# A hybrid decoder layer on one core: the order of the high and low input products within a weight slab

## The chip, the cores and the metric

The kernel runs on one NeuronCore of a Trainium2 chip. The metric is the device time of one execution in microseconds (us), as the median of repeated runs. Beside it there is one profiled execution, with a trace of every instruction on the engines: PE (TensorE, matrix products), PEld (its weight loads), DVE (VectorE), ACT (ScalarE), POOL (GpSimd) and SP (SyncE, which here issues loads).

## The reference

One decoding step of one layer, in float32, for 256 prompt tokens, 8 sample tokens and 16 meta tokens, with model width 2048 and feed-forward width 5632:

```python
hp = half_ffn(hp, ffn1_norm[l], ffn1_w_in[l], ffn1_w_out[l])
gq, gk, gv, gr, gad, sq, sk, sv, ga, gb = in_projection(hp, mix_norm[l], w_in[l])
...
gla_b = gla_branch_out(jnp.concatenate([o_meta, o_real], axis=1), gr, gla_out_norm[l], w_gla_o[l])
swa_b = swa_prompt(sq, sk, sv, swa_sinks[l]).astype(hp.dtype) @ w_swa_o[l]
hp = hp + merge(gla_b, swa_b, ga, gb, gate_bias[l], w_out[l])
...
hp = half_ffn(hp, ffn2_norm[l], ffn2_w_in[l], ffn2_w_out[l])
```

where `half_ffn(h)` is `h + 0.5 * ((silu(a) * b) @ w_out)` with `a, b` the two halves of `rmsnorm(h) @ w_in`. The same is done for the sample tokens with their caches. Nearly all of the arithmetic is products of the tokens with weight matrices that are each used once.

## The kernel before

**Tokens and precision.** All tokens stand side by side as columns: `TA` = 280 of them, or `TR` = 264 without the meta tokens. The model width lies on the partitions in `KD` = 16 tiles of 128. A product in float32 is made of three products in a rounded format: a value is split into a high part and the rest, a low part, and the kernel adds high weights by high inputs, high weights by low inputs, and low weights by high inputs. So each input exists as a pair of buffers (`x_hi`, `x_lo` and `y_hi`, `y_lo`), and each weight slab as `w_hi` and `w_lo`.

**Slabs.** The weights come in slabs of 128 output rows. SP loads a slab into `raw` (L344), ACT rounds it into `w_hi` (L547), DVE writes the remainder into `w_lo` (L893), and PE multiplies it; two buffers alternate. `slab` (L1349) waits until the PSUM bank is free and calls `product` (L1330), which issues all products of a slab into one bank: 48 for 16 tiles, or 33 for the 11 tiles of the second matrix of a feed-forward. `product` first waits for `hi_split`, then per tile `k` issues the high input (L1338) and the low input (L1339) with the same `w_hi` tile, then waits for `lo_split` and issues the low weights (L1344).

**Waits for input tiles.** Where a slab is the first to read an input that DVE and ACT are still making, `product` is given a function `ready`, called ahead of tile `k`, that waits for this tile's low part:

- `tiles_of_norm` (L1362): the first slab of the first feed-forward, of the input projection (L1394) and of the second feed-forward. It waits for `xlo_done`, which DVE counts up in `tile_lo` (L898).
- L1383: the first slab with the second matrix. A feed-forward goes in `CH` = 4 chunks: 11 pairs of slabs with the first matrix, each pair giving one tile of 128 hidden values (DVE L916 to L925, ACT L574 for the high part, DVE L929 for the low part), then 16 slabs of 11 tiles with the second matrix. The wait is for `slo_done`. With two feed-forwards there are eight such chunk boundaries.
- L1634: the first branch slab of the merge, on `olo_done` (DVE L1234). A branch slab (`branches`, L1626) is two products of 8 tiles each.
- L1645: the first slab of the output projection, on `mlo_done` (DVE L1282), whose tiles go in the order 4 to 15, then 0 to 3.

In the second feed-forward the roles of the buffers are swapped: the normed input is in `y`, the hidden values are in `x`.

**Beside.** In seven of the eight gate slabs of the decoding part, `product` is also given `beside` (L1612), which puts one-column products (L1598) after every second tile.

The order of the work on each engine is written out by hand, and semaphores keep it. The engine programs of ACT, DVE, POOL and SP don't depend on the order of the products inside a slab.

Of the kernel before, what the change touches and what calls it, by code (L numbers as in the profile page):

```python
# [27 lines left out]
P = 128  # L28
# [37 lines left out]
def build_layer(nc, t):  # L66
    ctx = ExitStack()
    with ctx:
        def sb(name, shape, dt=F32):
            return ctx.enter_context(nc.sbuf_tensor(name, shape, dt))  # L70
# [9 lines left out]
        w_hi = sb("w_hi", [P, 2, ROW], F32R)  # L80
# [1248 lines left out]
        def _(pe):  # L1329
            def product(out, b, ks, x, T, n, ready=None, beside=None):  # L1330


                pe.wait_ge(hi_split, n + 1)
                for k in ks:
                    if ready is not None:
                        ready(k)
                    w = w_hi[:, b, k * P:(k + 1) * P]
                    pe.matmul(out, w, x[0][:, k, 0:T], start=(k == ks[0]), stop=False)  # L1338
                    pe.matmul(out, w, x[1][:, k, 0:T], start=False, stop=False)  # L1339
                    if beside is not None:  # L1340
                        beside(k)
                pe.wait_ge(lo_split, n + 1)
                for k in ks:
                    last = pe.matmul(out, w_lo[:, b, k * P:(k + 1) * P], x[0][:, k, 0:T], start=False, stop=(k == ks[-1]))  # L1344
                    if beside is not None and k != ks[-1]:
                        beside(len(ks) + k)
                return last

            def slab(half, b, kt, x, T, ready=None, first=False, beside=None):  # L1349
                if not first:  # L1350
                    pe.wait_ge(bank_free, 2 * half + b - 1)
                product(bank[b][:, 0:T], b, range(kt), x, T, 2 * half + b, ready, beside).then_inc(slab_done, 1)
# [36 lines left out]
            x = (x_hi, x_lo)  # L1389
# [69 lines left out]
            for u in range(8):  # L1459
                T = TR if u < 2 else TA  # L1460
# [13 lines left out]
            for e in range(24):  # L1474
# [8 lines left out]
                if e == 3:  # L1483
# [3 lines left out]
                    for n in range(4):  # L1487
                        for c in range(4):
                            b, g = 2 * c + n // 2, n % 2
# [11 lines left out]
                if e == 6:  # L1501
# [5 lines left out]
                    for n in range(3):  # L1507
                        for c in range(4):
                            rows = slice(32 * c, 32 * c + 32)
                            if n < 2:  # L1510
                                last = pe.matmul(bank[2][rows, 0:256], pT_pad[:, 2 * c + n, :], v_win[:, 2 * c + n, :],
                                                 start=(n == 0), stop=False)
# [63 lines left out]
                if e >= 16:  # L1576
                    j, h = e - 16, (e - 16) // 2
                    cols = slice(j * P, j * P + P)
                    out = bank[2 + j % 2]
# [46 lines left out]
            def branches(half, b, ready=None):  # L1626
                n = 2 * half + b
                pe.wait_ge(bank_free, n - 1)
                product(bank[2 + b][:, 0:TR], b, range(8, 16), y, TR, n)
                product(bank[b][:, 0:TR], b, range(8), y, TR, n, ready).then_inc(slab_done, 1)  # L1630
# [118 lines left out]
```

## Time and profile before

| | |
|---|---|
| median of 3 runs | 2370.15 us (2370.07 to 2372.05) |
| the profiled execution's own time | 2371.81 us |
| its span, first to last instruction | 2370.1 us |
| PE busy | 2318.4 us (98%), 18266 products |
| PEld busy | 2282.0 us (96%), 18266 weight loads |
| DVE busy | 1312.9 us (55%) |
| ACT busy | 913.9 us (39%) |
| POOL busy | 184.2 us (8%) |
| DMA | 401.71 MB, mean 169 GB/s |
| mean granted clock of PE | 0.99 |

How to read it: busy time of PE is pipelined, so the length of one product (0.28 or 0.29 us) is longer than the distance from its start to the next one's start; that distance, the spacing, is what the time is made of. The granted clock is a share of PE's full clock of 2.4 GHz: 1.00 is 2.4 GHz, 0.50 is 1.2 GHz. In a timeline row, the bracket at the end is the engine's idle time ahead of the instruction and what ended it. A row with x16 merges neighbours of one line.

### The profile page before, as it was taken

Reading aid. Unit: us, or ns where it says so; the run is one execution under the profiler, and the core shown is the slowest. Engines: PE = TensorE matmul, PEld = TensorE weight load, DVE = VectorE, ACT = ScalarE, POOL = GpSimd, SP = SyncE. Lnnn points to the kernel's source line nnn. Section 1 sums busy time; section 2 is a strip of 40 time slices with the busy share of each in tenths; the row PEclk is TensorE's granted clock in tenths of the full one; section 3 lists DMA queues with packets and bytes.
Section 4 is the critical chain, followed back from the end, with each engine's and each line's share of the span. In section 5 each row is a group of like instructions: output and inputs, shape, how many; then the busy total and the mean of one; then the engine's idle time right before and its main releaser. Section 6 shows DMA issues by size and latency. Waiting matters only on the chain.

```text
span 2370.1 us, 44948 instructions
## 1 busy us (share of the span) xinstructions
PE 2318.4 (98%) x18266; PEld 2282.0 (96%) x18266; DVE 1312.9 (55%) x1477; ACT 913.9 (39%) x960; POOL 184.2 (8%) x220
## 2 busy tenths in 40 slices
PE   7999999999999999999998999999999999999997
PEld 6999999999999999888998999999999999999997
DVE  6554555555555655555654655655555555555554
ACT  4333333333333443444444533443333333333332
POOL 4000000000000510002000200210000000000015
PEclk9999999999999999999999999999999999999998
DMA  5445444544544444336345545445455455445444
GB/s 187 164 161 180 172 171 157 186 163 156 189 165 166 160 170 157 121 125 200 125 164 183 196 154 182 169 176 182 163 191 185 171 172 194 183 164 196 177 168 135
DMA packets 67870, 401.71 MB, mean 169 GB/s; under 512 B 8655, under 2 KB 12615, under 8 KB 32343
## 3 DMA queue, kind: packets, MB, share of 16 engines
q1 hardware_dynamic: 63047, 387.07, 46.3%
q0 software_dynamic: 3696, 11.65, 1.4%
q10 hardware_dynamic: 1056, 1.97, 0.3%
q8 instruction: 53, 0.87, 0.1%
q14 instruction: 18, 0.15, 0.0%
HBM read 391.38 MB, written 9.27 MB: 169 GB/s over the span
## 4 chain that ended last, share of the span: by engine, by line
PE 94%; DVE 3%; ACT 1%; issue 1%; POOL 1%; DMA 0%; DVEq 0%; SPq 0%; ACTq 0%; POOLq 0%
PE bank L1338 31%; PE bank L1344 30%; PE bank L1339 30%; DVE w_lo L893 1%; ACT w_hi L547 1%; PE bank L317 1%; DVE x_lo L898 0%; PE bank L1456 0%; POOL scratch L525 0%; PE bank L1598 0%; PE bank L1454 0%; DVE scratch L1246 0%; DVE hT L1324 0%; PE bank L1609 0%; PE bank L1433 0%
## 5 line engine op out<-in xcount | busy, mean ns | idle before, releaser
L547 ACT ACTIVATE w_hi<-raw 128x2048 fp32r<-128x2048 f32 (+1 forms) x404 | 705.5, 1746 | 1248.0 <-PE bank L1344 1198.2
L893 DVE TENSOR_TENSOR w_lo<-raw,w_hi 128x2048 fp32r<-128x2048 f32 (+1 forms) x404 | 845.0, 2091 | 478.3 <-ACT w_hi L547 478.3
L1338 PE MATMUL bank<-x_hi,w_hi 128*128 128x264 f32 (+1 forms) x3456 | 894.5, 293 | 16.3 <-DVE x_lo L898 11.6
L1339 PE MATMUL bank<-x_lo,w_hi 128*128 128x264 f32 (+1 forms) x3456 | 883.5, 289 | 0.0
L1338 PEld LDWEIGHTS bank<-x_hi,w_hi 128*128 128x128 f32 x3456 | 656.0, 190 | 30.9 <-issue 11.1
L1339 PEld LDWEIGHTS bank<-x_lo,w_hi 128*128 128x128 f32 x3456 | 656.4, 190 | 0.1
L1338 PE MATMUL bank<-y_hi,w_hi 128*128 128x264 f32 (+1 forms) x2368 | 598.0, 287 | 6.1 <-DVE y_lo L1234 5.6
L1339 PE MATMUL bank<-y_lo,w_hi 128*128 128x264 f32 (+1 forms) x2368 | 596.5, 287 | 0.0
L1344 PE MATMUL bank<-x_hi,w_lo 128*128 128x264 f32 (+1 forms) x3456 | 472.1, 288 | 0.0
L1338 PEld LDWEIGHTS bank<-y_hi,w_hi 128*128 128x128 f32 x2368 | 447.1, 189 | 7.5 <-DVE y_lo L1234 6.9
L1344 PEld LDWEIGHTS bank<-x_hi,w_lo 128*128 128x128 f32 x3456 | 449.2, 189 | 0.0
L1339 PEld LDWEIGHTS bank<-y_lo,w_hi 128*128 128x128 f32 x2368 | 447.8, 189 | 0.0
L1344 PE MATMUL bank<-y_hi,w_lo 128*128 128x264 f32 (+1 forms) x2368 | 322.6, 286 | 0.0
L1344 PEld LDWEIGHTS bank<-y_hi,w_lo 128*128 128x128 f32 x2368 | 303.2, 189 | 0.0
L417 POOL MEMSET scratch<- 128x280 f32 x4 | 1.3, 332 | 1563.7 <-issue 737.9
L947 DVE SCALAR_TENSOR_TENSOR hT<-bank,hT 128x280 f32 (+3 forms) x128 | 56.4, 441 | 116.8 <-PE bank L1344 116.6
L922 DVE TENSOR_TENSOR scratch<-bank,rstd 128x280 f32<-128x280 f32 (+1 forms) x88 | 38.8, 441 | 131.2 <-PE bank L1344 131.2
L916 DVE TENSOR_TENSOR scratch<-bank,rstd 128x280 f32<-128x280 f32 (+1 forms) x88 | 38.8, 441 | 120.5 <-PE bank L1344 120.5
L423 POOL TENSOR_TENSOR scratch<-scratch 128x264 f32<-128x264 f32 (+1 forms) x56 | 81.5, 1455 | 4.9
L421 POOL TENSOR_TENSOR scratch<-hT 128x264 f32 (+2 forms) x56 | 37.8, 675 | 125.0 <-DVE hT L1309 68.3
L984 DVE SCALAR_TENSOR_TENSOR proj<-bank,rstd 128x280 f32<-128x280 f32 (+1 forms) x28 | 12.3, 441 | 55.1 <-PE bank L1344 55.1
L925 DVE TENSOR_TENSOR scratch<-scratch 128x280 f32<-128x280 f32 (+1 forms) x88 | 38.9, 442 | 3.1
(272 smaller groups left out, 871.8 us busy)
## 6 DMA issues: line engine op xcount, KB each, us to landing
raw<-in_w_in SPq DMA_DIRECT2D x176, 1024.0 KB, 4.8
raw<-in_w_out SPq DMA_DIRECT2D x128, 704.0 KB, 4.1
raw<-in_w_proj SPq DMA_DIRECT2D x52, 1024.0 KB, 4.8
raw<-in_w_merge SPq DMA_DIRECT2D x32, 1024.0 KB, 4.8
raw<-in_w_o SPq DMA_DIRECT2D x16, 1024.0 KB, 4.8
scratch<-in_state_in POOLq DMA_DIRECT2D x8, 512.0 KB, 4.2
out_state_s<-scratch POOLq DMA_DIRECT2D x8, 512.0 KB, 5.4
hT<-in_xT SPq DMA_DIRECT2D x4, 560.0 KB, 7.3
```

The costliest lines, as they stand in the source:

```text
L317: last = pe.matmul(bank[BANKS[lev][tt]][:, h * P:h * P + P], a[:, h, s_cols], b[:, h, s_cols], start=True, stop=True)
L421: pool.tensor_tensor(sq[:, 0:T], h, h, ALU.mult).then_inc(sq_done, 1)
L423: pool.tensor_tensor(acc[:, 0:T], acc[:, 0:T], sq[:, 0:T], ALU.add).then_inc(acc_done, tiles)
L547: act.activation(w_hi[:, b, 0:kt * P], raw[:, b, 0:kt * P], ACT.Copy).then_inc(hi_split, 1)
L893: dve.tensor_tensor(w_lo[:, b, 0:kt * P], raw[:, b, 0:kt * P], w_hi[:, b, 0:kt * P].bitcast(F32), ALU.subtract).then_inc(lo_split, 1)
L916: dve.tensor_tensor(a_n[:, 0:T], bank[0][:, 0:T], rstd[:, 0:T], ALU.mult).then_inc(bank_free, 1)
L922: dve.tensor_tensor(b_n[:, 0:T], bank[1][:, 0:T], rstd[:, 0:T], ALU.mult).then_inc(bank_free, 1)
L925: dve.tensor_tensor(s32[:, 0:T], act_a[:, 0:T], b_n[:, 0:T], ALU.mult).then_inc(s_done, 1)
L947: dve.scalar_tensor_tensor(hT[:, m, 0:T], bank[b][:, 0:T], 0.5, hT[:, m, 0:T], ALU.mult, ALU.add).then_inc(bank_free, 1)
L1338: pe.matmul(out, w, x[0][:, k, 0:T], start=(k == ks[0]), stop=False)
L1339: pe.matmul(out, w, x[1][:, k, 0:T], start=False, stop=False)
L1344: last = pe.matmul(out, w_lo[:, b, k * P:(k + 1) * P], x[0][:, k, 0:T], start=False, stop=(k == ks[-1]))
```

## The change

In `product`, the loop over the tiles issues only the products of the high inputs; a second loop then issues those of the low inputs with the same `w_hi` tiles; the low weights follow as before. The call of `ready` stays in the first loop, and so does `beside`.

```diff
                 for k in ks:
                     if ready is not None:
                         ready(k)
-                    w = w_hi[:, b, k * P:(k + 1) * P]
-                    pe.matmul(out, w, x[0][:, k, 0:T], start=(k == ks[0]), stop=False)
-                    pe.matmul(out, w, x[1][:, k, 0:T], start=False, stop=False)
+                    pe.matmul(out, w_hi[:, b, k * P:(k + 1) * P], x[0][:, k, 0:T], start=(k == ks[0]), stop=False)
                     if beside is not None:
                         beside(k)
+                for k in ks:
+                    pe.matmul(out, w_hi[:, b, k * P:(k + 1) * P], x[1][:, k, 0:T], start=False, stop=False)
                 pe.wait_ge(lo_split, n + 1)
                 for k in ks:
                     last = pe.matmul(out, w_lo[:, b, k * P:(k + 1) * P], x[0][:, k, 0:T], start=False, stop=(k == ks[-1]))
```

What it does to PE's program, at the two kinds of places that matter most. (No instruction of DVE, ACT, POOL or SP is moved.) First, PE before, at a chunk boundary of the first feed-forward, the last three tiles of the first slab with the second matrix and the start of the next slab:

```order
L1338 MATMUL bank<-y_hi,w_hi 128x280 [waits slo_done]
L1339 MATMUL bank<-y_lo,w_hi 128x280
L1338 MATMUL bank<-y_hi,w_hi 128x280 [waits slo_done]
L1339 MATMUL bank<-y_lo,w_hi 128x280
L1338 MATMUL bank<-y_hi,w_hi 128x280 [waits slo_done]
L1339 MATMUL bank<-y_lo,w_hi 128x280
L1344 MATMUL bank<-y_hi,w_lo 128x280 [waits lo_split]
L1344 MATMUL bank<-y_hi,w_lo 128x280 x10
L1338 MATMUL bank<-y_hi,w_hi 128x280 [waits hi_split,bank_free]
```

And PE with the change, the same slab whole and the start of the next:

```order
L1337 MATMUL bank<-y_hi,w_hi 128x280 [waits slo_done,hi_split,bank_free]
L1337 MATMUL bank<-y_hi,w_hi 128x280 [waits slo_done] x10
L1341 MATMUL bank<-y_lo,w_hi 128x280 x11
L1344 MATMUL bank<-y_hi,w_lo 128x280 [waits lo_split]
L1344 MATMUL bank<-y_hi,w_lo 128x280 x10
L1337 MATMUL bank<-y_hi,w_hi 128x280 [waits hi_split,bank_free]
```

The wait for the last tile stood behind 20 products and stands now behind 10; the low inputs, which need no wait of their own, come after it.

Second, PE before, at the start of the output projection, its last three tiles and the start of the next slab:

```order
L1338 MATMUL bank<-x_hi,w_hi 128x264 [waits mlo_done]
L1339 MATMUL bank<-x_lo,w_hi 128x264
L1338 MATMUL bank<-x_hi,w_hi 128x264 [waits mlo_done]
L1339 MATMUL bank<-x_lo,w_hi 128x264
L1338 MATMUL bank<-x_hi,w_hi 128x264 [waits mlo_done]
L1339 MATMUL bank<-x_lo,w_hi 128x264
L1344 MATMUL bank<-x_hi,w_lo 128x264 [waits lo_split]
L1344 MATMUL bank<-x_hi,w_lo 128x264 x15
L1338 MATMUL bank<-x_hi,w_hi 128x264 [waits hi_split,bank_free]
```

And PE with the change, the same slab and the start of the next:

```order
L1337 MATMUL bank<-x_hi,w_hi 128x264 [waits mlo_done,hi_split,bank_free]
L1337 MATMUL bank<-x_hi,w_hi 128x264 [waits mlo_done] x15
L1341 MATMUL bank<-x_lo,w_hi 128x264 x16
L1344 MATMUL bank<-x_hi,w_lo 128x264 [waits lo_split]
L1344 MATMUL bank<-x_hi,w_lo 128x264 x15
L1337 MATMUL bank<-x_hi,w_hi 128x264 [waits hi_split,bank_free]
```

Behind the wait for the last tile stood 2 products and the 16 of the low weights; now 1, the 16 low inputs and the 16 of the low weights stand there.

## Rows read from the trace of the kernel before

**Rows 1.** The page's chain of waits by line, shares of the span.

```profile
PE bank L1338 31%; PE bank L1344 30%; PE bank L1339 30%; DVE w_lo L893 1%; ACT w_hi L547 1%; PE bank L317 1%; DVE x_lo L898 0%; PE bank L1456 0%; POOL scratch L525 0%; PE bank L1598 0%; PE bank L1454 0%; DVE scratch L1246 0%; DVE hT L1324 0%; PE bank L1609 0%; PE bank L1433 0%
```

**Rows 2.** The page's groups: weight loads of the products with the low inputs.

```profile
L1339 PEld LDWEIGHTS bank<-x_lo,w_hi 128*128 128x128 f32 x3456 | 656.4, 190 | 0.1
```

**Rows 3.** PE's timeline, first feed-forward (start us, length us), 280 columns.

```profile
304.23 0.29 PE L1338 MATMUL bank<-x_hi,w_hi 128*128 128x280 f32 x1
308.35 2.22 PE L1344 MATMUL bank<-x_hi,w_lo 128*128 128x280 f32 x16
310.41 0.29 PE L1338 MATMUL bank<-x_hi,w_hi 128*128 128x280 f32 x1
```

**Rows 4.** PE's timeline, second feed-forward, 264 columns, moving operand in y.

```profile
1645.38 0.28 PE L1338 MATMUL bank<-y_hi,w_hi 128*128 128x264 f32 x1
1649.29 2.10 PE L1344 MATMUL bank<-y_hi,w_lo 128*128 128x264 f32 x16
1651.22 0.28 PE L1338 MATMUL bank<-y_hi,w_hi 128*128 128x264 f32 x1
```

**Rows 5.** Timelines of PE and DVE, the first and the last of eight chunk boundaries.

```profile
162.23 0.29 PE L1338 MATMUL bank<-y_hi,w_hi 128*128 128x280 f32 x1
...
163.87 0.45 DVE L929 TENSOR_TENSOR y_lo<-scratch,y_hi 128x280 fp32r<-128x280 f32 x1 [0.50 <-ACT y_hi L574]
...
164.81 0.29 PE L1338 MATMUL bank<-y_hi,w_hi 128*128 128x280 f32 x1
...
2287.87 0.28 PE L1338 MATMUL bank<-x_hi,w_hi 128*128 128x264 f32 x1
...
2289.46 0.43 DVE L929 TENSOR_TENSOR x_lo<-scratch,x_hi 128x264 fp32r<-128x264 f32 x1 [0.49 <-ACT x_hi L574]
```

**Rows 6.** Timelines of DVE and PE, the first slab of the kernel.

```profile
12.88 9.74 DVE L898 SCALAR_TENSOR_TENSOR x_lo<-hT,gains,x_hi 128x280 fp32r<-128x280 f32 x12
...
22.93 0.43 PE L1338 MATMUL bank<-x_hi,w_hi 128*128 128x280 f32 x1
...
23.40 3.62 PE L1344 MATMUL bank<-x_hi,w_lo 128*128 128x280 f32 x16
```

**Rows 7.** Timelines of PE and DVE, the first slab of the input projection.

```profile
841.48 0.28 PE L1338 MATMUL bank<-x_hi,w_hi 128*128 128x264 f32 x1
...
843.54 0.62 DVE L898 SCALAR_TENSOR_TENSOR x_lo<-hT,gains,x_hi 128x280 fp32r<-128x280 f32 x1 [0.60 <-ACT x_hi L550]
```

**Rows 8.** The same two, the first slab of the second feed-forward.

```profile
1579.98 0.28 PE L1338 MATMUL bank<-y_hi,w_hi 128*128 128x264 f32 x1
...
1581.19 0.59 DVE L898 SCALAR_TENSOR_TENSOR y_lo<-hT,gains,y_hi 128x264 fp32r<-128x264 f32 x1 [0.58 <-ACT y_hi L550]
```

**Rows 9.** Timelines of PE and DVE, the first slab of the output projection.

```profile
1484.46 0.33 PE L1338 MATMUL bank<-x_hi,w_hi 128*128 128x264 f32 x1
...
1489.21 0.43 DVE L1282 TENSOR_TENSOR x_lo<-proj,x_hi 128x264 fp32r<-128x264 f32 x1 [0.49 <-ACT x_hi L861]
...
1489.70 0.39 PE L1338 MATMUL bank<-x_hi,w_hi 128*128 128x264 f32 x1 [1.03 <-DVE x_lo L1282]
1489.93 0.28 PE L1339 MATMUL bank<-x_lo,w_hi 128*128 128x264 f32 x1
```

**Rows 10.** PE's timeline, the first branch slab of the merge.

```profile
1369.64 0.59 PE L1338 MATMUL bank<-y_hi,w_hi 128*128 128x264 f32 x1 [0.71 <-DVE y_lo L1234]
...
1370.25 1.96 PE L1344 MATMUL bank<-y_hi,w_lo 128*128 128x264 f32 x8
```

**Rows 11.** Stretches: us, busy us (xcount) of PE, PEld, DVE, ACT, POOL; clock, DMA share, GB/s.

```profile
33.40:36.70 3.30, 0.73 (x4) 0.24 (x2) 2.82 (x3) 1.78 (x2) 2.63 (x8) 1.00 0.33 84
36.80:40.10 3.30, 2.88 (x12) 2.88 (x13) 2.26 (x5) 2.56 (x3) 0.00 (x0) 0.50 0.53 223
...
1364.60:1374.70 10.10, 7.48 (x29) 6.56 (x30) 4.33 (x10) 3.51 (x5) 3.15 (x4) 0.50 0.28 104
...
1487.40:1490.80 3.40, 2.37 (x20) 2.15 (x19) 1.65 (x5) 2.04 (x2) 0.34 (x1) 1.00 0.01 5
```

## The prediction

> **What bounds the kernel now.** Read the chain of waits first. Three lines of `product` carry it: the high inputs 31%, the low weights 30%, the low inputs 30% [rows 1]. So the end is set by the spacing of PE's products and by the few waits ahead of them, not by loads or by the splitting on ACT and DVE. The second view is PE's timeline in a steady slab, which gives the spacing of each kind [rows 3, 4]. The third is the timelines of PE and DVE side by side at the slabs that wait for input tiles [rows 5 to 10]: there the reader is to see how long before its use a tile's low part is finished, since that margin is what the change consumes. The last is the table of stretches, for the granted clock around pauses of PE [rows 11].
>
> All sums are against the profiled execution: its span is 2370.1 us, its own time 2371.81 us (1.7 us lie around the span), which is 1.66 us above the median of the runs, 2370.15 us. I add my differences to that median. A measurement of this kernel can tell about 0.2%, or 4.7 us, from no change.
>
> **The change: what stays.** Products, weight loads and bytes are the same in number. ACT, DVE, POOL and SP keep their programs, and the waits for `hi_split` and `lo_split` stay ahead of the same 32 (or 22) and 16 (or 11) products. Nothing is removed from the chain. The one-column products beside seven decoding slabs stand after every second product instead of every fourth; their state was already waited for ahead of the slab, so I cost them at nothing.
>
> **Moved: the waits for tiles.** `ready(k)` still stands ahead of the high input of tile k, though it waits for the low part, and only half as much work stands ahead of each later tile. Where PE is early, it now stops; behind the stopped product all the low inputs are queued that could have run.
>
> *Chunk boundaries, eight times.* The slab starts at 162.23 and tile 10 is reached at 164.81, after 20 products. Its low part is done at 163.87 + 0.45 = 164.32, so nobody waits [rows 5]. With the change tile 10 is reached after 10 products at 128.75 ns [rows 3]: 163.52. PE answers a finished tile 0.06 us later (1489.64 to 1489.70 [rows 9]), here at 164.38. That is a new wait of 0.86 us. The first product after a wait takes 0.23 us to the next one's start [rows 9] instead of 0.12: another 0.11. At the last boundary the start is 2287.87, ten products at 122.2 ns [rows 4] end at 2289.09, the tile is there at 2289.46 + 0.43 + 0.06 = 2289.95: 0.86 again [rows 5]. All eight have the same program, so 8 x 0.97 = **+7.8 us** (6.9 if the restart is hidden).
>
> *Input projection.* Start 841.48, 15 products end at 843.31, tile 15 is there at 843.54 + 0.62 + 0.06 = 844.22 [rows 7]: 0.91 + 0.11 = **+1.0 us**.
>
> *Second feed-forward.* Start 1579.98, 15 products end at 1581.81, the tile is there at 1581.19 + 0.59 + 0.06 = 1581.84 [rows 8]: **+0.1 us**, nearly hidden.
>
> *Output projection.* Here PE already waits 1.03 us for the last tile, until 1489.70 [rows 9]. It will wait until the same moment, but then 1 + 16 + 16 products are left where 2 + 16 were: 15 x 122.2 ns = **+1.8 us**.
>
> *Kernel start.* The last tile is done at 12.88 + 9.74 = 22.62, and PE reaches it at 22.93 with 2 + 16 products left [rows 6]; with the change 33. The low weights there take 3.62 us for 16, a spacing of some 0.22 us, against 2.22 us later [rows 3, 6]: the clock is at its low level until shortly before the slab ends. If it rises at the same moment, the 15 extra products run after that: 15 x 128.75 ns = **+1.9 us**; if it does not, 3.5 us.
>
> *Merge.* The last tile comes at 1369.64 with PE waiting [rows 10]; in a product of 8 tiles, 7 more are left behind it. The clock is granted at 0.50, 1.2 GHz, until 1374.7 [rows 11], and eight products take 1.96 us [rows 10], 0.22 us apart. So 0.85 us (at 122.2 ns, if the rise comes at the same moment) to 1.5 us; I take **+1.0 us**.
>
> **Added: a possible fall of the clock.** From 1484.46 to 1489.70 PE ran 31 products; now 16 are spread over those 5.2 us, so about 1.8 us of work, 35%. In the trace a stretch with 0.73 us of 3.30 busy (22%) was followed by one at 0.50, and one with 2.37 of 3.40 (70%) was not [rows 11]. The new stretch lies nearer the first. A fallen stretch ran 12 products in 3.30 us [rows 11] where 25.6 would fit at 128.75 ns: 1.75 us lost. Part may fall into the remaining wait, so **+1.5 us**, between 0 and 3.5 (two such stretches). The pauses of 0.97 us at the boundaries are as long as the one at 1489 that the clock survived; I cost their clock at nothing.
>
> **Moved: the spacing itself.** The low weights are the nearest row to the new order, 16 products with a new weight tile each and one moving buffer. With 280 columns there is no difference: 4.12 us for 32 products of alternating kind, 2.06 us for 16 low weights, 128.75 ns in both [rows 3]. With 264 columns from the y buffers it is 3.91 / 32 = 122.2 ns against 1.93 / 16 = 120.6 ns [rows 4]. 88 slabs of the second feed-forward and the 16 branch slabs of the merge read y: 104 x 32 = 3328 products, 1.6 ns each, **-5.2 us**. The rows are read to 0.01 us, and a part of the difference belongs to each slab's start, which stays; the ends are 0 and, if the 264-column slabs that read x gain a little too, -7.5.
>
> Is reuse of a weight tile lost? The trace has 3456 weight loads for the 3456 low inputs, with a mean of 190 ns [rows 2]: the second product of a pair already loads its weights again, and its pair runs no faster than low weights that are new every time [rows 3]. So I cost this at nothing. The Trainium skill, "TensorE: Matmul & The Clock Gate", part 2 (step by step), says that the load is a separate instruction because weights usually stay put, so that one load serves many products; that speaks for the old order. By that rule the low inputs would lose a free ride, and the sum would grow by 5824 loads as far as they show; this trace doesn't agree that there is one to lose.
>
> **Sum:** 7.8 + 1.0 + 0.1 + 1.8 + 1.9 + 1.0 + 1.5 - 5.2 = +9.9 us. The predicted median is 2370.15 + 9.9 = **2380.0 us**, slower by 0.4%. The lower ends (6.9, 1.0, 0, 1.8, 1.9, 0.85, 0, -7.5) give +5.0, the upper ones (7.8, 1.0, 0.1, 1.8, 3.5, 1.5, 3.5, 0) +19.2.
>
> **The rivals.**
> - *Waits appear, but the spacing stays as it is.* For it: 280 columns show no difference. Against it: rows 4. Then 9.9 + 5.2 = 15.1 us: 2385.3 us.
> - *Spacing gains everywhere what rows 4 show for y.* 11,648 products (5824 pairs) x 1.6 ns = 18.6 us instead of 5.2: 15.1 - 18.6 = -3.5, or 2366.6 us, no difference that can be told. Against it: rows 3.
> - *Faster.* The same mechanism turns the sign where all 11,648 products gain more than (15.1 + 4.7) / 11,648 = 1.7 ns. At 2.0 ns it is 15.1 - 23.3 = -8.2 us: 2362.0 us. No row shows so much.
> - *Weight reuse was real.* If the low inputs' loads came out into the open at 190 instead of 128 ns, 5824 x 62 ns = 361 us: 2731 us. Rows 2 and 3 speak against it. That the change does not do what it says is excluded by PE's order.
>
> **How the numbers follow.** The waits follow from one program and times that repeat, so I am sure of their sign. Forecast (waits, a gain of spacing in y): 0.62. Spacing unchanged: 0.22. Gain everywhere: 0.10. Faster: 0.04. Reuse: 0.02. Slower by over 4.7 us: 0.62 + 0.22 + 0.02 = 0.86; within: 0.10; faster: 0.04. The range takes in the forecast's lower end and the second case with a fallen clock for somewhat longer: 2375 to 2387 us, which leaves out about 2 in 10.
>
> **What would show it.** PE's list of waits should have eight new entries of some 0.9 us at the first product line with DVE's line 929 as the releaser, one like it at the input projection, and a longer one at the output projection, with the granted clock at 0.50 behind it if that step is right. In a steady slab of the second feed-forward the first 32 products should take about 3.86 us instead of 3.91. The prediction is wrong if the boundaries show no wait, or if the spacing of the 280-column slabs, which I leave alone, moves by more than 0.3 ns (7104 products: some 2 us).

## The result, and the profile after

The changed kernel takes 2378.57 us (median of 9 runs, 2374.53 to 2379.13); beside it the kernel before took 2370.35 us (median of 9, 2369.2 to 2372.05). The ratio is 1.0031, with a 95% interval of 1.0021 to 1.0042: slower by 8.2 us. A second measurement (run E8 below) gave 1.0028, 1.0017 to 1.0039, or 7.0 us. The profiled execution of the change took 2376.46 us (span 2374.7 us), 4.65 us more than the profiled one of before (2371.81 us). It lies below its own median, and that of before lies above its own; falls of the clock of this size are shown below.

The page of the changed kernel: busy time, and the chain of waits by line.

```profile
PE 2311.1 (97%) x18266; PEld 2272.3 (96%) x18266; DVE 1314.0 (55%) x1477; ACT 913.8 (38%) x960; POOL 181.0 (8%) x220
...
PE bank L1341 30%; PE bank L1344 30%; PE bank L1337 30%; DVE w_lo L893 1%; ACT w_hi L547 1%; PE bank L317 1%; DVE x_lo L898 1%; PE bank L1456 0%; POOL scratch L525 0%; PE bank L1598 0%; PE bank L1454 0%; DVE scratch L1246 0%; DVE hT L1324 0%; PE bank L1609 0%; DVE rstd L903 0%
```

The same number of products and loads, and the same three carriers of the chain as in [rows 1]: nothing else became the bound. PE's busy time fell by 7.3 us while the span grew by 4.6, so PE must stand idle more. Its list of waits (line waited at and releaser; us in all, times, longest) says where:

```profile
PE bank L1337 <- DVE x_lo L898: 15.9, 12, 10.2
...
PE bank L1337 <- DVE y_lo L1234: 7.1, 4, 4.0
...
PE bank L1337 <- DVE x_lo L929: 2.8, 4, 0.7
PE bank L1337 <- DVE y_lo L929: 2.8, 4, 0.7
...
PE bank L1337 <- DVE x_lo L1282: 2.3, 3, 1.5
```

The same list of the kernel before has these:

```profile
PE bank L1338 <- DVE x_lo L898: 11.6, 2, 10.2
PE bank L1338 <- DVE y_lo L1234: 5.6, 3, 3.3
...
PE bank L1338 <- DVE x_lo L1282: 1.0, 1, 1.0
...
PE bank L1400 <- DVE small_r L977: 0.2, 1, 0.2
```

The two rows with L929 are the eight chunk boundaries; before, that line was not in the list at all. L898 had 2 waits and has 12, L1234 had 3 and has 4, L1282 had 1 and has 3. PE's timeline shows each place (start, length, and in the bracket the idle time and its releaser):

```profile
21.89 1.44 PE L1337 MATMUL bank<-x_hi,w_hi 128*128 128x280 f32 x3 [0.34 <-DVE x_lo L898]
23.13 3.94 PE L1341 MATMUL bank<-x_lo,w_hi 128*128 128x280 f32 x16
26.86 2.82 PE L1344 MATMUL bank<-x_hi,w_lo 128*128 128x280 f32 x16
29.52 2.22 PE L1337 MATMUL bank<-x_hi,w_hi 128*128 128x280 f32 x16
...
163.60 1.45 PE L1337 MATMUL bank<-y_hi,w_hi 128*128 128x280 f32 x10
165.74 0.40 PE L1337 MATMUL bank<-y_hi,w_hi 128*128 128x280 f32 x1 [0.69 <-DVE y_lo L929]
165.98 1.58 PE L1341 MATMUL bank<-y_lo,w_hi 128*128 128x280 f32 x11
...
849.45 0.39 PE L1337 MATMUL bank<-x_hi,w_hi 128*128 128x264 f32 x1 [0.74 <-DVE x_lo L898]
...
1371.32 0.59 PE L1337 MATMUL bank<-y_hi,w_hi 128*128 128x264 f32 x1 [0.94 <-DVE y_lo L1234]
...
1486.02 0.73 PE L1337 MATMUL bank<-x_hi,w_hi 128*128 128x264 f32 x4
1487.10 0.75 PE L1337 MATMUL bank<-x_hi,w_hi 128*128 128x264 f32 x4 [0.35 <-DVE x_lo L1282]
1488.27 1.52 PE L1337 MATMUL bank<-x_hi,w_hi 128*128 128x264 f32 x7 [0.42 <-DVE x_lo L1282]
1491.30 0.39 PE L1337 MATMUL bank<-x_hi,w_hi 128*128 128x264 f32 x1 [1.51 <-DVE x_lo L1282]
1491.53 2.97 PE L1341 MATMUL bank<-x_lo,w_hi 128*128 128x264 f32 x16
1494.29 2.82 PE L1344 MATMUL bank<-x_hi,w_lo 128*128 128x264 f32 x16
1496.95 0.28 PE L1337 MATMUL bank<-x_hi,w_hi 128*128 128x264 f32 x1
...
1643.24 2.10 PE L1337 MATMUL bank<-y_hi,w_hi 128*128 128x264 f32 x16
1645.17 2.10 PE L1341 MATMUL bank<-y_lo,w_hi 128*128 128x264 f32 x16
1647.11 2.10 PE L1344 MATMUL bank<-y_hi,w_lo 128*128 128x264 f32 x16
1649.04 2.10 PE L1337 MATMUL bank<-y_hi,w_hi 128*128 128x264 f32 x16
```

Three readings. At the boundary ten products are issued, then PE waits for the eleventh tile. The bracket says 0.69 us, but a shown product ends later than the next one could start: the eleventh would have come 0.13 us after the tenth, and 163.60 + 10 x 0.129 = 164.89 against 165.74 is 0.85. In addition the product after a wait is 0.40 us long, and its successor starts 0.24 us behind it instead of 0.13; together 0.96. At the output projection the first slab stretches from 1486.02 to 1491.53 for its 16 high products, and the two rows behind it take 2.76 and 2.66 us for 16 products instead of 1.93. In the steady slab of the second feed-forward the 48 products take 5.80 us (1643.24 to 1649.04), where [rows 4] have 5.84. DVE's timeline at the boundary has the releaser, done at 165.24 + 0.45 = 165.69:

```profile
165.24 0.45 DVE L929 TENSOR_TENSOR y_lo<-scratch,y_hi 128x280 fp32r<-128x280 f32 x1 [0.51 <-ACT y_hi L574]
```

The table of stretches for PE's clock (length, busy us of PE, PEld, DVE, ACT and POOL, granted clock, DMA share, GB/s), of the changed kernel:

```profile
38.80:42.00 3.20, 2.10 (x16) 2.11 (x17) 2.19 (x5) 2.21 (x3) 0.00 (x0) 1.00 0.00 0
931.50:938.00 6.50, 4.22 (x44) 3.87 (x43) 3.41 (x5) 3.67 (x6) 0.70 (x2) 1.00 0.47 167
1485.90:1491.20 5.30, 2.98 (x18) 2.09 (x16) 4.71 (x7) 1.41 (x3) 0.33 (x1) 1.00 0.48 190
1492.50:1495.80 3.30, 3.30 (x17) 3.30 (x16) 2.29 (x1) 0.08 (x1) 0.00 (x0) 0.50 0.00 0
```

The last two rows are a new fall to 1.2 GHz: behind 5.3 us in which PE was shown busy for 2.98, spread over four pieces, came 3.3 us at 0.50. The first two rows are the opposite. In the profiled execution of before, the clock was at 0.50 from 36.8 to 40.1 [rows 11] and also here (kernel before, the same view):

```profile
931.10:937.80 6.70, 6.53 (x37) 6.52 (x38) 3.69 (x9) 1.83 (x10) 0.00 (x0) 0.50 0.46 159
```

In the profiled execution of the change neither fall happened. In that of run E8, the same program again, both did, for some 3.3 us each:

```profile
41.10:44.40 3.30, 3.30 (x16) 3.30 (x15) 2.69 (x3) 0.83 (x2) 0.00 (x0) 0.50 0.00 0
...
938.80:942.10 3.30, 3.30 (x15) 3.30 (x16) 2.31 (x9) 0.85 (x5) 0.00 (x0) 0.50 0.57 186
```

**Where the 4.65 us are.** I matched the 419 distances from one slab's first product to the next one's, after against before, and summed the differences by place (distances that differ by under 0.25 us, at slabs that wait for no tile of their own, by shape):

| place | forecast | after | E8 |
|---|---|---|---|
| kernel start | +1.9 | +2.6 | +2.3 |
| eight boundaries | +7.8 | +7.7 | +7.7 |
| input projection | +1.0 | +0.5 | +0.5 |
| second feed-forward's start | +0.1 | +0.1 | +0.1 |
| merge (+1.75, then -0.71) | +1.0 | +1.0 | +1.1 |
| output projection with its clock | +3.3 | +3.4 | +3.4 |
| spacing: y, 264 columns | -5.2 | -4.7 | -4.7 |
| spacing: x, 264 columns, 16 tiles | 0 | -2.6 | -2.5 |
| spacing: x, 264 columns, 11 tiles | 0 | +0.8 | +1.3 |
| spacing: 280 columns | 0 | +0.1 | +0.3 |
| falls of the clock near 37 and 931 | 0 | -4.3 | -1.5 |
| ends, rest | 0 | -0.1 | -0.6 |
| sum (of the unrounded values) | +9.9 | +4.7 | +7.5 |

The two executions of one program differ by 2.9 us, and 2.8 of these are the two falls. The 17 runs of the change on record lie in two groups with a gap between them, 4 from 2374.5 to 2376.5 and 13 from 2378.2 to 2379.3, which fits that size. The 4 have a mean granted clock of 0.992 or 0.993, the 13 of 0.990 or 0.991. That it is these two falls in every run is inferred, since the place of a fall is known only for the two profiled executions.

### The profile page after: what moved, and what is told of

Same layout as the page of the kernel before. It is cut to its first block, busy times and chain, and to the rows that moved or that the text cites. A ratio compares the mean times of both kernels' runs of the same rounds, so it can differ in the third digit from the quotient of the medians.

```text
span 2374.7 us, 44948 instructions
## 1 busy us (share of the span) xinstructions
PE 2311.1 (97%) x18266; PEld 2272.3 (96%) x18266; DVE 1314.0 (55%) x1477; ACT 913.8 (38%) x960; POOL 181.0 (8%) x220
## 4 chain that ended last, share of the span: by engine, by line
PE 94%; DVE 3%; ACT 1%; issue 1%; POOL 1%; DMA 0%; DVEq 0%; SPq 0%; ACTq 0%; POOLq 0%
PE bank L1341 30%; PE bank L1344 30%; PE bank L1337 30%; DVE w_lo L893 1%; ACT w_hi L547 1%; PE bank L317 1%; DVE x_lo L898 1%; PE bank L1456 0%; POOL scratch L525 0%; PE bank L1598 0%; PE bank L1454 0%; DVE scratch L1246 0%; DVE hT L1324 0%; PE bank L1609 0%; DVE rstd L903 0%
## 5 line engine op out<-in xcount | busy, mean ns | idle before, releaser
L1337 PE MATMUL bank<-x_hi,w_hi 128*128 128x264 f32 (+1 forms) x3456 | 496.6, 292 | 24.2 <-DVE x_lo L898 15.9
L1337 PEld LDWEIGHTS bank<-x_hi,w_hi 128*128 128x128 f32 x3456 | 454.4, 189 | 40.6 <-issue 11.1
L1341 PE MATMUL bank<-x_lo,w_hi 128*128 128x264 f32 (+1 forms) x3456 | 473.5, 288 | 0.0
L1341 PEld LDWEIGHTS bank<-x_lo,w_hi 128*128 128x128 f32 x3456 | 449.5, 189 | 0.0
L1337 PE MATMUL bank<-y_hi,w_hi 128*128 128x264 f32 (+1 forms) x2368 | 325.4, 287 | 10.3 <-DVE y_lo L1234 7.1
L1341 PE MATMUL bank<-y_lo,w_hi 128*128 128x264 f32 (+1 forms) x2368 | 322.3, 286 | 0.0
L1337 PEld LDWEIGHTS bank<-y_hi,w_hi 128*128 128x128 f32 x2368 | 305.0, 189 | 12.7 <-DVE y_lo L1234 8.2
L1341 PEld LDWEIGHTS bank<-y_lo,w_hi 128*128 128x128 f32 x2368 | 304.3, 189 | 0.0
```

Of the source, the lines that this page charges most:

```text
L1337: pe.matmul(out, w_hi[:, b, k * P:(k + 1) * P], x[0][:, k, 0:T], start=(k == ks[0]), stop=False)
L1341: pe.matmul(out, w_hi[:, b, k * P:(k + 1) * P], x[1][:, k, 0:T], start=False, stop=False)
```

## The experiments

The theory on trial has two parts with opposite signs: in the 13 slabs that wait for input tiles, grouping puts half of the work behind the last wait (a loss of some 13 to 15 us); in all others the new sequence of products runs closer together (a gain of 5 to 8 us). E1 and E2 separate them, E4 and E5 change what the waiting slabs do, and E3, E6, E7, E9 and E10 ask what in the sequence makes the spacing. Diffs are against the changed kernel where nothing else is said; "pairs" is before's order within a slab.

**E1: grouped only where no tile is waited for.**

```diff
-                for k in ks:
+                if ready is None:
+                    for k in ks:
...
+                else:
+                    for k in ks:
+                        ready(k)
+                        w = w_hi[:, b, k * P:(k + 1) * P]
+                        pe.matmul(out, w, x[0][:, k, 0:T], start=(k == ks[0]), stop=False)
+                        pe.matmul(out, w, x[1][:, k, 0:T], start=False, stop=False)
```

> High products first and low products after them only in the slabs that wait for no input tile; the 13 slabs that wait (kernel start, input projection, second feed-forward, 8 chunk boundaries, merge, output projection) keep high and low in turn. Theory (new waits cost some 15 us, the grouped order itself saves by its spacing): no new wait, only the gain of the spacing, 5 to 7 us less than before, about 2364 us, and the 264-column slabs that read y take 5.80 us instead of 5.85. Rival (the grouped order is itself the slower one, say by weight tiles that are loaded again): slower than before by about 8 us, 2378 us, with longer spacing in the steady slabs.

Measured: 2363.92 us against 2371.53; ratio 0.9969 (0.9957 to 0.9981), 7.6 us faster. In the profiled execution the spacing is worth -6.0 us by the same account as above, against +0.2 at the merge; the rest is the kernel start (-0.5, first two slabs together, though this slab's order is that of before) and a shorter fall near 931 (-1.5). So the spacing alone is a gain, and the part without waits is worth keeping.

**E2: grouped only in the 13 slabs that wait.** The condition is turned round.

```diff
-                for k in ks:
+                if ready is not None:
+                    for k in ks:
...
```

> The reverse: only the 13 slabs that wait for input tiles are grouped, all others keep high and low in turn. Theory: the full price of the waits without the gain, +7.7 us at the boundaries, +0.5 to 1 at the input projection, +1.8 at the output projection and up to 1.7 more if the clock falls there, 1.9 to 2.7 at the start, 1 at the merge: 13 to 16 us slower than before, 2383 to 2386 us, and with the first run's gain the two add up to the change. Rival (the waits are hidden later, or the order is the cause): within 3 us of before.

Measured: 2382.97 us; ratio 1.0055 (1.0041 to 1.0068), 11.4 us slower, below what was expected. By place: boundaries 0.95 to 0.97 each, start +2.65, input projection +0.5, second feed-forward's start +0.1, merge +0.6, output projection +3.3, which is 14.9, and the spacing of all other slabs is unchanged to 0.2 us in all. Most of the shortfall is the clock again: the profiled execution had neither of the falls near 37 and 931 (-4.25 us), and a shorter one at a decoding slab (-0.5). Of the five runs the one with before's mean granted clock, 0.990, took 2386.24 us, 14.7 above before. So the waits have the size they have in the change, and the two halves add up by place (14.9 - 6.0 + 0.2 = 9.1; the change 15.4 - 6.3 = 9.1), while the medians do not (11.4 - 7.6 = 3.8 against 7.0 to 8.2). The falls, which strike the profiled executions differently, have the size for that; for the medians this is inferred.

**E4: grouped everywhere, but each kind waits for its own part.** The high products wait for the high part of a tile (ACT's counters) and the low products for the low part.

```diff
                     if ready is not None:
-                        ready(k)
+                        ready[0](k)
...
                 for k in ks:
+                    if ready is not None:
+                        ready[1](k)
...
-                    slab(h1, 0, FC, s, T, ready=lambda k: pe.wait_ge(slo_done, f0 + c * FC + k + 1))
+                    slab(h1, 0, FC, s, T, ready=(lambda k: pe.wait_ge(shi_done, f0 + c * FC + k + 1),
+                                                  lambda k: pe.wait_ge(slo_done, f0 + c * FC + k + 1)))
...
```

> The change as it is, but the high products wait for the high part of a tile alone and the low products for the low part. Theory: the high part at a chunk boundary is done 0.48 us before the low part, so each of the eight waits shrinks from 0.86 us to about 0.4, together 3.9 us; at the input projection from 0.9 to 0.3; at the start nearly all of the 2 to 2.7 us goes, since the low products now follow the tiles; at the output projection and the merge 0.5 us each. Together some 7 us less than the change: 2370 to 2372 us, like before. Rival (the waits at the eight boundaries are not what costs): no more than 2 us less than the change.

Measured: 2369.97 us; ratio 0.9996 (0.9987 to 1.0005): level with before, some 8.6 us under the change. The timeline of E4 at a boundary and at the output projection, and the latter's stretch with two behind it:

```profile
162.94 1.45 PE L1337 MATMUL bank<-y_hi,w_hi 128*128 128x280 f32 x10
164.60 0.40 PE L1337 MATMUL bank<-y_hi,w_hi 128*128 128x280 f32 x1 [0.21 <-ACT y_hi L574]
...
1486.10 1.99 PE L1337 MATMUL bank<-x_hi,w_hi 128*128 128x264 f32 x15
1490.93 0.39 PE L1337 MATMUL bank<-x_hi,w_hi 128*128 128x264 f32 x1 [2.84 <-ACT x_hi L861]
```

```profile
1485.90:1491.20 5.30, 2.46 (x20) 2.25 (x20) 4.71 (x8) 1.41 (x3) 0.33 (x1) 1.00 0.56 198
1490.00:1494.00 4.00, 3.07 (x25) 3.07 (x26) 2.14 (x3) 2.23 (x2) 0.27 (x1) 1.00 0.00 0
1494.00:1497.50 3.50, 3.50 (x31) 3.50 (x30) 1.73 (x3) 2.24 (x2) 1.33 (x2) 1.00 0.39 82
```

At the boundary the wait has another releaser, ACT, and is shorter: a step of 0.47 to 0.51 us instead of 0.96. So about half of the change's cost there came from holding high products back for a low part that they don't read. At the output projection 15 products run at once and then PE pauses for 2.84 us, longer than any pause of the change there; yet the clock stays at 1.00, and the step is +1.4 instead of +3.4. So neither the longest pause nor the busy time tells the two apart: in the stretch from 1485.9 to 1491.2 E4 was shown busy for 2.46 us and kept its clock, the change for 2.98 and lost it. They differ in how the work lies: nearly in one piece here, in four pieces there. That this decides is not shown; E4 was profiled once.

**E5: grouped in slabs of 16 tiles without waits; where the last tiles come late, the low weights follow tile by tile.** The 8-tile products of the other branch slabs are grouped too. The kernel start, the second product of the first branch slab and the output projection's first slab drain in this way; boundaries, input projection and the 11-tile slabs keep pairs.

```diff
+                if ready is not None and drain:
+                    rest = []
+                    for i, k in enumerate(ks):
+                        ready(k)
...
+                        pe.matmul(out, w, x[0][:, k, 0:T], start=(i == 0), stop=False)
+                        pe.matmul(out, w, x[1][:, k, 0:T], start=False, stop=False)
+                        rest.append(k)
+                        if i == 3:
+                            pe.wait_ge(lo_split, n + 1)
+                        if i >= 3:
+                            for m in rest:
+                                last = pe.matmul(out, w_lo[:, b, m * P:(m + 1) * P], x[0][:, m, 0:T], start=False,
+                                                 stop=(m == ks[-1]))
+                            rest = []
+                    return last
...
```

> A version meant to beat both: grouped only in the 16-tile slabs that wait for nothing; high and low in turn in the slabs at the chunk boundaries, the input projection and the second feed-forward's start, and in the 11-tile slabs; and in the three slabs in which PE waits for tiles even before the change (kernel start, merge, output projection) the low-weight products of each tile follow as soon as the tile is there. Theory (waits are filled, spacing gain kept): the first run's 7.6 us, 1.4 us more from the 11-tile slabs with 264 columns (4.03 back to 4.01 us), 1.1 us at the output projection, 0.9 to 1.5 at the merge, about 1 at the start: some 11 to 12 us less than before, about 2359 us. Rival (the waits there are set by what comes after them): no more than 2 us less than the first run.

Measured: 2361.24 us against 2371.56; ratio 0.9962 (0.9947 to 0.9976). It is 10.3 us faster than before and beats both kernels, two microseconds short of what was expected. Against E1 it is 2.7 us faster, between the rival's 2 and the theory's 4. By place, against the profiled execution of before, the merge gave 0.7 us and the output projection 0.8; the first two slabs of the kernel gave 0.5, as in E1, which has no draining there; and keeping pairs in the 11-tile slabs avoided the 0.8 that E1 loses. The timeline shows where the rest stayed:

```profile
20.25 0.29 PE L1340 MATMUL bank<-x_lo,w_hi 128*128 128x280 f32 x1
20.38 0.28 PE L1346 MATMUL bank<-x_hi,w_lo 128*128 128x280 f32 x1
...
32.02 0.71 PE L1385 MATMUL bank<-scratch,ones 128*128 128x280 f32 x2 [2.55 <-DVE scratch L973]
...
1486.33 2.18 PE L1354 MATMUL bank<-x_hi,w_hi 128*128 128x264 f32 x16 [0.62 <-ACT w_hi L547]
```

At the start PE is some 4 us ahead, and then stands 2.55 us at the sum of squares, which DVE has not finished: a stall filled in one place is met again at the next thing that is late. The same happens behind the output projection, where PE now waits 0.62 us for ACT's rounding of the next slab.

**E3: high product of tile k, then low product of tile k + 8** (plain slabs only), so that neighbours never share a weight tile but the two kinds still alternate.

```diff
+                    for i, k in enumerate(kl):
+                        pe.matmul(out, w_hi[:, b, k * P:(k + 1) * P], x[0][:, k, 0:T], start=(i == 0), stop=False)
+                        m = kl[(i + len(kl) // 2) % len(kl)]
+                        pe.matmul(out, w_hi[:, b, m * P:(m + 1) * P], x[1][:, m, 0:T], start=False, stop=False)
```

> For the cause of the spacing: in the slabs that wait for nothing, the high product of tile k is followed by the low product of the tile half a slab further on, so each product has another weight tile than the one before it, but the moving buffers still alternate between high and low. If the spacing of before comes from loading one weight tile twice in a row, these slabs run like the grouped ones: 264 columns from y 120.8 ns, 5.80 us a slab, total about 2364 us. If it comes from alternating between two moving buffers, they run like before: 122 ns, 5.85 us a slab, total about 2370 us.

Measured: 2374.12 us; ratio 1.0010 (1.0001 to 1.0019). The slab times (table below) are before's within 7 ns, except the 11-tile slabs of 280 columns, which lose 27. So before's wider spacing is there without any weight tile loaded twice in a row. The Trainium skill, "TensorE: Matmul & The Clock Gate", Part 2 (step by step), says that decoupled loads let one load serve several products; in this kernel every product has its own load (18266 of each, before and after), and neither order of them shows a saving from a repeated tile.

**E6: before's order, the second product reading the high input too.** The low inputs are left out of all slabs. Diff against the kernel before:

```diff
-                    pe.matmul(out, w, x[1][:, k, 0:T], start=False, stop=False)
+                    pe.matmul(out, w, x[0][:, k, 0:T], start=False, stop=False)
```

> For the spacing: order and waits of the kernel before, but the second product of each pair reads the high inputs too (the low inputs are left out of the sum), so one weight tile is used twice in a row and the moving buffer never alternates. If alternating between two moving buffers is the cause, the 264-column 16-tile slabs fall to 5.80 us from 5.85 and 5.87. If it is the repeated weight tile, they stay.

Measured: 2373.05 us (one run; before 2371.56 beside it). The spacing did not move. The low weights of two neighbouring slabs start 5.85 us apart, as before:

```profile
1644.68 2.10 PE L1344 MATMUL bank<-y_hi,w_lo 128*128 128x264 f32 x16
...
1650.53 2.10 PE L1344 MATMUL bank<-y_hi,w_lo 128*128 128x264 f32 x16
```

So the alternation between two buffers is not the cause either.

**E7: blocks of four tiles, high then low** (plain slabs).

```diff
+                    for i in range(0, len(kl), 4):
+                        for k in kl[i:i + 4]:
+                            pe.matmul(out, w_hi[:, b, k * P:(k + 1) * P], x[0][:, k, 0:T], start=(k == ks[0]), stop=False)
...
+                        for k in kl[i:i + 4]:
+                            pe.matmul(out, w_hi[:, b, k * P:(k + 1) * P], x[1][:, k, 0:T], start=False, stop=False)
```

> Again the spacing: in the slabs that wait for nothing, blocks of four tiles, first their high inputs, then their low ones, so the buffer changes 8 times in a slab instead of 32. If each change of buffer costs, the 264-column slabs lie a quarter of the way from 5.80 to 5.85 us, about 5.81; if only the pairwise pattern is slow, at 5.80.

Measured: 2364.14 us (one run). The slabs of 16 tiles that read y have the full gain, those that read x a third of it (table below), which neither expectation gives.

**E8: the changed kernel again,** beside E5, E6 and E7 (no edit).

> The change itself once more, on the same chip as the others. The two parts measured alone add up to 3.8 us (7.6 less and 11.4 more), the change was measured at 8.2 us more. If the parts add up and the rest is where the clock happens to fall (at 36.7 and 931 us of the kernel before, 4.3 us together, not in the profiled run of the change), its runs lie between 4 and 9 us above before, in two or three groups. If the parts don't add up, all of its runs lie near 8 us above.

Measured: 2378.51 us against 2371.56; ratio 1.0028 (1.0017 to 1.0039). Its account is in the table of places. Its runs lie 4.4 to 7.8 us above before's median, in two groups, as the first of the two theories has it.

**E9: two passes over the tiles in order, the buffer changing with every product** (high of tile 0, low of tile 1, high of tile 2, ...; then the others; plain slabs).

```diff
+                    for turn in range(2):
+                        for i, k in enumerate(kl):
+                            pe.matmul(out, w_hi[:, b, k * P:(k + 1) * P], x[(i + turn) % 2][:, k, 0:T],
+                                      start=(turn == 0 and i == 0), stop=False)
```

> The staggered run, and the one whose low products read the high inputs, kept the spacing of before to the nanosecond, so neither the repeated weight tile nor the change of buffer makes it. What those orders have in common with before is how the tiles' places follow each other: an even one, an even one, an odd one, an odd one (264 columns are 1056 bytes, so neighbouring tiles of a buffer start half a 64-byte piece apart). Here the buffer changes at every product but the tile goes up by one each time, even and odd in turn. If the sequence of places is the cause, the 264-column 16-tile slabs take 5.80 us as grouped ones do; if it is something else in alternating, 5.85 and 5.87.

Measured: 2363.58 us against 2371.93 (one run each). The kinds alternate as before, and the spacing is that of the change: 5.80 us per slab, from x and from y. This confirms E6: what counts is which tile follows which. The expectation's premise on places holds for y alone, whose tiles lie 264 columns apart in the buffer; those of x lie 280 apart (L76), also where 264 columns of each are read. No run shows that pieces of 64 bytes play a part.

```profile
877.32 2.10 PE L1353 MATMUL bank<-x_hi,w_lo 128*128 128x264 f32 x16
883.12 2.10 PE L1353 MATMUL bank<-x_hi,w_lo 128*128 128x264 f32 x16
...
1644.23 2.10 PE L1353 MATMUL bank<-y_hi,w_lo 128*128 128x264 f32 x16
...
1650.03 2.10 PE L1353 MATMUL bank<-y_hi,w_lo 128*128 128x264 f32 x16
```

**E10: grouped like the change, but with the tiles in the order 0, 2, 1, 3, 4, 6, 5, 7 and so on** (plain slabs, the low weights in this order too).

```diff
+                    for i in range(0, len(kl) - 3, 4):
+                        kl[i + 1], kl[i + 2] = kl[i + 2], kl[i + 1]
```

> The counterpart: grouped by buffer, but the tiles go 0, 2, 1, 3, 4, 6, 5, 7 and so on, so even and odd places come in pairs. If the sequence of places is the cause, the 264-column slabs lose the gain, in all three groups: 5.85 us or more. If grouping by buffer is what helps, they stay at 5.80.

Measured: 2370.67 us against 2371.93 (one run each). The sequence alone undoes nearly all of the gain for y, although all is grouped by kind; for x it does not, against what was expected:

```profile
875.07 2.10 PE L1346 MATMUL bank<-x_hi,w_lo 128*128 128x264 f32 x16
880.87 2.10 PE L1346 MATMUL bank<-x_hi,w_lo 128*128 128x264 f32 x16
...
1648.41 2.11 PE L1346 MATMUL bank<-y_hi,w_lo 128*128 128x264 f32 x16
1654.26 2.11 PE L1346 MATMUL bank<-y_hi,w_lo 128*128 128x264 f32 x16
```

The spacing experiments in one table: median distance in ns between the first products of neighbouring slabs with no other work between them, worked out from each trace.

| slabs (products each) | before | change | E3 | E6 | E7 | E9 | E10 |
|---|---|---|---|---|---|---|---|
| 264 columns, y, 48 | 5847 | 5800 | 5847 | 5847 | 5800 | 5800 | 5840 |
| 264 columns, y, 24 | 2927 | 2900 | 2920 | 2927 | 2900 | 2900 | 2920 |
| 264 columns, x, 48 | 5867 | 5800 | 5867 | 5867 | 5847 | 5800 | 5800 |
| 264 columns, x, 33 | 4007 | 4030 | 4013 | 4007 | 4027 | 4028 | 4018 |
| 280 columns, x, 48 | 6180 | 6180 | 6180 | 6180 | 6167 | 6180 | 6200 |
| 280 columns, y, 33 | 4240 | 4240 | 4267 | 4240 | 4247 | 4240 | 4260 |

Settled: with 264 columns and 16 or 8 tiles, a sequence in which the tile moves on by one with every product runs at 120.8 ns per product over the whole slab (5800 / 48), and before's, which stays on a tile for two, at 121.8 (y) or 122.2 (x). Neither repeated weights (absent in E3, spacing as before) nor alternating buffers (absent in E6, spacing as before; present in E9, spacing as in the change) are needed for the wider spacing. Open: the rule behind it. The weight tile and the input tile advance together in every order, so the runs don't tell which of the two sequences matters. x and y answer differently to E7 and E10, and the 11-tile slabs go the other way. Nor is it a matter of neighbours alone: in the slabs of the output projection the 16 low weights, whose order the change leaves as it was, took 1.95 us before and 1.93 with it, a quarter of the gain there.

## Why the prediction was right, and where its terms were off

The forecast was 2380.0 us, the measurement 2378.57 us (E8: 2378.51), slower as forecast. It was right by the mechanism named: the waits cost more than the spacing gives back. Term by term, by the table of places:

- **Boundaries: right.** Eight of 0.96 us, 7.7 in all for a forecast of 7.8. The signs named in advance came: eight entries with DVE's line 929 as the releaser. The list shows 0.7 us for each rather than 0.9, since a shown product includes a tail that the forecast's distance from start to start leaves out. That the clock survives these pauses also held: no fall follows any of them.
- **Output projection: right in both halves, the clock by luck.** 1.8 for the late products and 1.5 for the clock make 3.3; 3.4 was measured, 3.3 and 3.4 in E2 and E8. That the clock half is a separate thing is shown by E4: the high part that it waits for is there 0.4 us earlier in the slab, the clock stays, and 1.4 is left. But the reason given for the fall does not hold. The 35% were counted by spacing, the 22% and 70% of [rows 11] by shown busy time; by shown busy time the new stretch has 2.98 of 5.30 us, 56%, nearer the case that did not fall, and E4's 2.46 of 5.30, 46%, did not fall either. What makes the clock fall there stays open.
- **Merge: right** (+1.0). It is a step of +1.75 and a return of -0.71 in the next slab, which starts later and so runs less of its length ahead of the clock's rise; the forecast has the net.
- **Kernel start: too small,** 1.9 against 2.6 and 2.3. The step was "if it rises at the same moment". It rose later: the 16 low inputs from 23.13 take 3.73 us, all at the slow spacing, and of the low weights behind them, 16 in 2.66 us, a part too. The first record of the clock in the trace, at 1.00, stands at 26.5 us before, at 28.1 with the change and at 27.4 in E8; about half of the delay, 0.8 and 0.4 us, is lost at half the clock, and this roughly makes up the difference (an estimate). Whether the change itself delays the rise is not shown: in seven executions with before's order in this slab (before, E1, E3, E6, E7, E9, E10) it lies anywhere from 23.8 to 27.8, and the end of the second slab moves by 0.95 us with it. In E5, where PE has more to do from the beginning, it lies at 16.5, and the spacing is already 0.13 us at 20.25. The upper end of that term, 3.5, covered it (15 x 0.22 us is 3.3).
- **Input projection: too large,** 1.0 against 0.5. The step itself is 0.98, but before waited at L1400 right behind the slab (0.2 us in its list), which the later PE no longer does: from L1360 to L1400 it takes 0.26 us instead of 0.80. The forecast looked at the slab and not at what is late next. The 0.1 us for the second feed-forward's start came as forecast.
- **Spacing: sign and size right in sum, wrong in its parts.** Forecast -5.2 for y alone, measured -4.7 there (the first 32 products of a slab take 3.87 us, 1643.24 to 1647.11; 3.86 was named). The x slabs of 16 tiles, which I took at 0, gained 2.6, and those of 11 tiles lost 0.8 to 1.3; -6.3 in all. [Rows 3, 4] had no 264-column slab that reads x, so a kind with 68 slabs was costed without a row of its own. The 280-column slabs stayed, as was required.
- **Clock: a term that the forecast lacked.** Falls near 37 and 931 belong to the kernel before as much as to the change, and come in one execution and not in the next: 4.3 us of the difference between the two profiled executions, 1.5 with E8's. Without this row the sum is 9.0 (9.0 in E8's as well), against 9.9 forecast. The sum was made against an execution 1.7 us above the median, in which both falls were present.

That the sum came so close is in part luck: the start came out 0.7 us dearer than forecast, the input projection 0.5 cheaper and the gain of spacing 1.1 larger, so that of these three misses only 0.9 us is left.

**The rivals.** "Spacing stays as it is" (2385.3 us) falls: E1 shows 6.0 us of spacing gain. "Gain everywhere" and "faster" fall on the 280-column slabs, whose median is the same before, in the change, E1 and E8. Weight reuse falls twice: no kind of slab got slower by more than 33 ns (E8, 4040 against 4007 for 33 products), where 11 loads of 62 ns, 0.7 us, were priced, and E3 shows no effect of a repeated tile.

## What to carry to other kernels

Before products are regrouped, look at each slab that waits for its inputs and count the products that stand behind the last wait: the regrouping moves work from ahead of the wait to behind it, and costs there the time by which the tile then comes too late. Apply a reordering only where nothing is waited for: this alone turned 8 us slower into 7.6 faster (E1). Where inputs come late do the opposite, all that can be done per tile as it arrives: this gave about 1.5 us more by place, and with pairs kept in the 11-tile slabs 10.3 faster (E5), with the same products. When a profiled execution is compared with another, first compare where the clock fell in each: here that alone was 4.3 us, as much as the whole difference.

## What the runs showed of the hardware that I had not expected

- The distance between products depends on the sequence of tiles: 120.8 ns when each product takes the next tile, 121.8 to 122.2 ns when two share one, at 264 columns in slabs of 16 tiles; at 280 these two orders are alike (128.75 ns in slabs of 16 tiles), and other orders differ from them by up to 0.8 ns (E3, 11 tiles). The Trainium skill, "TensorE: Matmul & The Clock Gate", Back-to-back issue gap, gives columns / 2.4 + 2.5 ns for a single product by itself, an estimate of 112.5 ns at 264 columns; the products here, each with a load of its own, stand 120.8 ns or more apart, on the average of a slab, in every order.
- The clock fell after 5.3 us with 2.98 us of work in pieces and no pause over 1.51 us, in three executions of three (the change, E2, E8), and did not after a single pause of 2.84 us behind a dense run of products, with 2.46 us busy in the same 5.3 (E4, one execution).
- A wait costs more than its idle time: at 280 columns the product behind it is shown with 0.40 us instead of 0.29, and the next one starts 0.24 us after it instead of 0.13.
